# Spreading state parameters over the partitions by TensorE products instead of broadcast transfers

**Profile.** How to read it: one execution, slowest core, us unless ns; L and a number is a source line. 1 busy time by engine, 2 the same in 40 slices (tenths; PEclk the granted TensorE clock), 3 DMA queues, 4 the chain that set the end, 5 groups by cost and what they waited for, 6 DMA issues and landing times.

```text
span 466.7 us, 17093 instructions; the slowest of 8 cores (454.8 to 466.7 us)
## 1 busy us (share of the span) xinstructions
PE 388.3 (83%) x7977; PEld 357.4 (77%) x7977; DVE 182.8 (39%) x398; ACT 89.1 (19%) x129; POOL 59.7 (13%) x118
## 2 busy tenths in 40 slices
PE   2999999989999877987788797768979777888791
PEld 1888888878888877986677797757869777877790
DVE  2545051992421133576266088754612011001006
ACT  3546228650631411100000000000000000001003
POOL 4840683030000910000000000000000000000000
PEclk9999999999999988999999798999889889888997
DMA  7999799999999997999999988999999999999941
GB/s 211 284 304 335 220 314 295 310 281 281 276 292 299 288 276 233 289 279 322 322 304 307 278 250 288 328 333 303 296 296 318 318 325 318 335 304 307 285 166 56
DMA packets 38262, 133.31 MB, mean 286 GB/s; under 512 B 5408, under 2 KB 6432, under 8 KB 37936
## 3 DMA queue, kind: packets, MB, share of 16 engines
q1 hardware_dynamic: 37872, 128.00, 88.0%
q0 software_dynamic: 320, 4.23, 3.3%
HBM read 131.40 MB, written 0.81 MB: 283 GB/s over the span
## 4 chain that ended last, share of the span: by engine, by line
PE 75%; issue 13%; DVE 5%; DMA 4%; ACT 3%; SPq 0%; DVEq 0%
PE ps L668 53%; PE ps L521 5%; PE ps L523 5%; PE ps L522 5%; DMA raw<-in_w 2%; PE ps L607 2%; DMA raw<-in_xp 1%; DVE pw L940 1%; PE ps L625 1%; PE ps L677 1%; PE ps L635 1%; PE ps L537 1%; PE ps L591 1%; ACT L852 1%; DVE pw L938 1%
## 5 line engine op out<-in xcount | busy, mean ns | idle before, releaser
L668 PE MATMUL ps<-xo,raw 128*64 128x80 f32 (+1 forms) x4608 | 178.3, 237 | 27.7 <-issue 27.5
L668 PEld LDWEIGHTS ps<-xo,raw 128*64 128x64 f32 x4608 | 171.0, 140 | 35.1 <-issue 34.2
L668 PE MATMUL ps<-sgc,raw 128*64 128x80 f32 x1024 | 40.6, 241 | 8.3 <-issue 8.1
L668 PEld LDWEIGHTS ps<-sgc,raw 128*64 128x64 f32 x1024 | 38.9, 143 | 9.5 <-issue 9.0
L906 DVE TENSOR_TENSOR wl<-raw,wh 128x1024 fp32r<-128x1024 f32 x16 | 19.7, 1232 | 63.9 <-ACT wh L735 63.8
L521 PE MATMUL ps<-wh,xh 128*128 128x512 f32 x90 | 36.3, 404 | 1.8 <-DVE wl L906 1.8
L523 PE MATMUL ps<-wh,xl 128*128 128x512 f32 x90 | 35.5, 395 | 0.0
L522 PE MATMUL ps<-wl,xh 128*128 128x512 f32 x90 | 35.5, 394 | 0.0
L668 PE MATMUL ps<-ya,raw 128*64 128x80 f32 x512 | 22.0, 254 | 6.6 <-issue 6.4
L668 PEld LDWEIGHTS ps<-ya,raw 128*64 128x64 f32 x512 | 21.2, 155 | 7.2 <-issue 7.2
L977 DVE TENSOR_TENSOR wp<-ps,b_sm 128x256 f32<-128x256 f32 x24 | 9.4, 418 | 39.5 <-PE ps L607 39.5
(11 more groups left out here) (207 smaller groups left out, 421.9 us busy)
## 6 DMA issues: line engine op xcount, KB each, us to landing
raw<-in_w SPq DMA_DIRECT2D x232, 512.0 KB, 7.4
pw<-pk_dram POOLq DMA_DIRECT2D x2, 2048.0 KB, 15.1
raw<-in_xp SPq DMA_DIRECT2D x8, 384.0 KB, 10.6
xo<-in_xo SPq DMA_DIRECT2D x4, 260.0 KB, 9.5
out_y<-y_out SPq DMA_DIRECT2D x4, 160.0 KB, 1.8
b_sm<-in_b_sm SPq DMA_DIRECT2D x1, 512.0 KB, 7.5
c_sm<-in_c_sm SPq DMA_DIRECT2D x1, 512.0 KB, 7.5
out_st<-st_out SPq DMA_DIRECT2D x1, 96.0 KB, 6.6
```

Source lines behind the costliest of these rows:

```text
L668: ins = pe.matmul(out[at:at + WIDE, :], raw[:, slot, kk * P + at:kk * P + at + WIDE], src[:, first + kk, own], start=first + kk == 0, stop ...
```

**Starting point.**

| | before |
|---|---|
| median of 3 runs | 472.62 us (469.8 to 472.63) |
| the profiled execution | 468.48 us |
| its span, slowest core (core 7) | 466.7 us |
| spans of the eight cores | 454.8 to 466.7 us |
| PE / PEld busy | 388.3 / 357.4 us |
| DVE / ACT / POOL busy | 182.8 / 89.1 / 59.7 us |
| DMA moved | 133.31 MB, mean 286 GB/s |
| of it q0, GpSimd's queue | 4.23 MB, 3.3% of 16 engines' span |

**Reference program.**

```python
def ssm_branch(u, h0_re, h0_im, a_re, a_im, log_dt, b_re, b_im, c_re, c_im, d, w_glu):
    dt = jnp.exp(log_dt.astype(f32))[:, None]
    mag = jnp.exp(a_re * dt)
    ang = a_im * dt
    lam_re = mag * jnp.cos(ang)
    lam_im = mag * jnp.sin(ang)
    ...
    pw_re, pw_im, h_re, h_im = lax.associative_scan(
        _complex_scan_combine, (lam_re_t, lam_im_t, bu_re, bu_im), axis=1)
    ...
    y = jax.nn.gelu(y)
    y = y * jax.nn.sigmoid(y @ w_glu.astype(f32))

def hybrid_layer(x, ...):
    proj = jnp.einsum('bld,dn->bln', x, w_in)
    u_a, z_a, b_c, c_c, h_c, z_c, g_a, g_c = jnp.split(proj, SPLIT_POINTS, axis=-1)
    y_a, hr, hi = ssm_branch(u_a, ...)
    y_a = (y_a * jax.nn.silu(z_a)) @ w_out_a
    y_c, new_buf = conv_branch(b_c, c_c, h_c, conv_buf, conv_w)
    y_c = (y_c * jax.nn.silu(z_c)) @ w_out_c
    merged = jax.nn.sigmoid(g_a) * y_a + jax.nn.sigmoid(g_c) * y_c
    out = merged @ w_o
```

**Modification.** The two rows per pair are stored in HBM as three exact float32r parts each, and loaded to three partitions (48 KB a transfer). TensorE multiplies them, 512 columns at a time, by a 3 x 128 matrix of the exponents, so that the sum is already exponent times parameter, on all 128 partitions, in PSUM banks 2 and 3. Four steps of two products serve the magnitudes, four the angles; ScalarE's exponentials and VectorE's roundings read PSUM, and each step's products wait until the step before has been read. The work is placed at halves of its own (`MAGS_AT`, `ANGLES_AT`, `TURNS_AT`; `PER_SIDE` is 8), the `za` jobs move from banks 2 and 3 to banks 0 and 1, and one multiplication by `back` on VectorE is gone.

```diff
--- before.py
+++ after.py
@@ -141,7 +141,7 @@
         if e[0] == "start":
             i = e[1]
             begun = begun or i == late
-            choice = (2, 3) if JOBS[i][0] == "za" else range(SUM_BANK) if begun else (0, 1)
+            choice = range(SUM_BANK) if begun else (0, 1)
             bank[i] = min((b for b in choice if b not in busy), key=lambda b: ended[b])
             busy.add(bank[i])
         if e[0] == "end":
@@ -172,7 +172,11 @@
 
 
 PK_AT = U_HALVES[3]
-POWERS_AT = PER_SIDE + 3
+MAGS_AT = (PER_SIDE + 1, PER_SIDE + 3, PER_SIDE + 5, PER_SIDE + 8)
+ANGLES_AT = (PER_SIDE + 10, PER_SIDE + 13, PER_SIDE + 16, PER_SIDE + 19)
+TURNS_AT = PER_SIDE + 30
+POWER_BANK = 2
+PARTS = 3
 UT_AT = U_END + 5
 CZ_AT = U_END + 8
 BZ_AT = [U_END + 14, U_END + 20]
@@ -240,7 +244,8 @@
     taps = sb("taps", [P, KH, TAPS])
     before = sb("before", [P, KH, SEQS, HALO])
     trow = sb("trow", [P, 2, ROWS])
-    back = sb("back", [P, 1])
+    back = sb("back", [PARTS, P], F32R)
+    back_in = sb("back_in", [PARTS, P])
     mask = sb("mask", [P, 1])
     dvec = sb("dvec", [P, KH])
     par = sb("par", [P, 3, NPAIR])
@@ -252,7 +257,6 @@
                                            "t2", "inv", "s_t")}
     s_i = sb("s_i", [P, NPAIR], I32)
     pk = sb("pk", [P, 4, NPAIR])
-    pkT = sb("pkT", [2 * NPAIR, P])
     S = sb("S", [P, 2, NPAIR, NT])
     iv = sb("iv", [P, 2, NPAIR, 1 + SEQS])
     st_out = sb("st_out", [P, 2, NPAIR, 1 + SEQS])
@@ -290,7 +294,11 @@
     u_pre = r("u_pre", [P, NT, D_SSM])
     e0 = r.at
     pw = [r(f"pw{i}", [P, GROUPS * STATE]) for i in range(2)]
+    rows = [nc.alloc_sbuf_tensor_at(f"rows{i}", [PARTS, GROUPS * STATE], F32R, offset=e0 + 4 * i * GROUPS * STATE) for i in range(2)]
     f0 = r.at
+    small = Region(f0)
+    pkT = small("pkT", [2 * NPAIR, PARTS, P], F32R)
+    pk_rest = small("pk_rest", [2 * NPAIR, P])
     pt = [r(f"pt{i}", [P, PCOLS]) for i in range(2)]
     g0 = r.at
     sz = r("sz", [P, KH, ROWS])
@@ -355,7 +363,7 @@
 
 
     ps = nc.alloc_psum_tensor("ps", [P, 8, 512], F32)
-    pk_dram = nc.dram_tensor("pk_dram", [2 * NPAIR, P], F32, kind="Internal").ap()
+    pk_dram = nc.dram_tensor("pk_dram", [PARTS, 2 * NPAIR, P], F32, kind="Internal").ap()
 
     raw_loaded = [sem(f"raw_loaded{i}") for i in range(RING)]
     hi_ready = sem("hi_ready")
@@ -374,7 +382,9 @@
     pkT_ready = sem("pkT_ready")
     pk_stored = sem("pk_stored")
     rows_loaded = [sem(f"rows_loaded{i}") for i in range(2)]
+    mag_done = sem("mag_done")
     mag_ready = sem("mag_ready")
+    angle_done = sem("angle_done")
     turn_ready = sem("turn_ready")
     turn_sin = sem("turn_sin")
     pw_ready = sem("pw_ready")
@@ -457,6 +467,10 @@
 
         engine.wait_ge(lo_ready, LOW_AT[s])
 
+    def both_banks(t):
+
+        return t[:, POWER_BANK:POWER_BANK + 2, :].rearrange("p b n -> p (b n)")
+
     def wait_job(engine, i):
 
         engine.wait_ge(half_done, LAST_HALF[i])
@@ -484,7 +498,7 @@
                 if s == ("h", 0):
                     sp.dma_start(par[:, :, :], d["par"]).then_inc(par_loaded, 16)
                 if s == ("h", 3):
-                    for name, to in (("ident", ident[:, :]), ("h0", h0[:, :, :, :]), ("back", back[:, :]), ("mask", mask[:, :]),
+                    for name, to in (("ident", ident[:, :]), ("h0", h0[:, :, :, :]), ("back", back_in[:, :]), ("mask", mask[:, :]),
                                      ("trow", trow[:, :, :]), ("dvec", dvec[:, :]), ("b_sm", b_sm[:, :, :, :]),
                                      ("taps", taps[:, :, :]), ("before", before[:, :, :, :]), ("eps", eps[:, :]),
                                      ("ln", ln[:, :, :])):
@@ -567,13 +581,36 @@
                         ins = three(out, x_h, x_l, k, (h, kk), first, last)
                 ins.then_inc(half_done, 1)
 
+            def times_back(i, row, done):
+
+                for c in range(2 * i, 2 * i + 2):
+                    ins = pe.matmul(ps[:, POWER_BANK + c % 2, :], back[:, :], rows[row][:, c * COLS:(c + 1) * COLS],
+                                    start=True, stop=True)
+                ins.then_inc(done, 1)
+
             def ssm(h):
+                for i in range(4):
+                    if h == MAGS_AT[i]:
+
+                        if i == 0:
+                            pe.wait_ge(pkT_ready, 1)
+                            pe.wait_ge(rows_loaded[0], 16)
+                            pe.wait_ge(u_evac, NT + 1)
+                        else:
+                            pe.wait_ge(mag_ready, i)
+                        times_back(i, 0, mag_done)
+                    if h == ANGLES_AT[i]:
+
+                        if i == 0:
+                            pe.wait_ge(rows_loaded[1], 16)
+                            pe.wait_ge(mag_ready, 4)
+                        else:
+                            pe.wait_ge(turn_ready, i)
+                        times_back(i, 1, angle_done)
                 if h == UT_AT:
 
                     pe.wait_ge(u_evac, 2 * (NT + 1))
-                    for bank in (2, 3):
-
-                        pe.wait_ge(bank_free[bank], 1)
+                    pe.wait_ge(turn_ready, 4)
                     for kt in range(KH):
                         ins = pe.transpose(ps[:, 2 + kt // 4, kt % 4 * ROWS:(kt % 4 + 1) * ROWS],
                                            u_own[0:ROWS, kt * P:(kt + 1) * P], ident[0:ROWS, 0:ROWS])
@@ -741,10 +778,11 @@
                     act.activation(c_in[out][:, :], c_in[x][:, :], ACT.Sin, scale=scale).then_inc(sin_out, 1)
                 act.activation(c_in["mag2"][:, :], ad, ACT.Exp, scale=float(P)).then_inc(sin_out, 1)
 
-            def magnitudes():
-
-                act.wait_ge(rows_loaded[0], 16)
-                act.activation(pw[0][:, :], pw[0][:, :], ACT.Exp, scale=back[:, 0:1]).then_inc(mag_ready, 1)
+            def magnitudes(i):
+
+                cols = slice(i * PCOLS, (i + 1) * PCOLS)
+                act.wait_ge(mag_done, i + 1)
+                act.activation(pw[0][:, cols], both_banks(ps), ACT.Exp).then_inc(mag_ready, 1)
 
             def power_sines(i):
 
@@ -782,13 +820,13 @@
                     evacuate(1)
                 if h == 4:
                     compact_sines()
-                if h == POWERS_AT:
-                    magnitudes()
-                for i, at in enumerate((3, 6, 12, 15)):
-                    if h == POWERS_AT + at:
+                for i in range(4):
+                    if h == MAGS_AT[i] + 1:
+                        magnitudes(i)
+                    if h == ANGLES_AT[i] + 3:
                         power_sines(i)
-                for i, at in enumerate((28, 29, 30)):
-                    if h == POWERS_AT + at:
+                for i, at in enumerate((1, 2, 3)):
+                    if h == TURNS_AT + at:
                         own_sines(i)
                 if h == UT_AT + 1:
                     act.wait_ge(uT_done, 1)
@@ -915,7 +953,14 @@
 
             def rows_out():
                 dve.wait_ge(pkT_done, 1)
-                dve.tensor_copy(pkT[:, :], ps[0:2 * NPAIR, PK_BANK, 0:P]).then_inc(pkT_ready, 1)
+                x = ps[0:2 * NPAIR, PK_BANK, 0:P]
+                high, middle, low = (pkT[:, n, :] for n in range(PARTS))
+                dve.wait_ge(const_loaded, CONST_LOADS)
+                chain.mark(dve.tensor_copy(back[:, :], back_in[:, :]))
+                link(dve.tensor_copy(high, x))
+                link(tt(pk_rest[:, :], x, high.bitcast(F32), ALU.subtract))
+                link(dve.tensor_copy(middle, pk_rest[:, :]))
+                tt(low, pk_rest[:, :], middle.bitcast(F32), ALU.subtract).then_inc(pkT_ready, 1)
 
             def nearest_less(turns, whole):
 
@@ -925,16 +970,15 @@
             def power_turns(i):
 
                 cols = slice(i * PCOLS, (i + 1) * PCOLS)
-                if i == 0:
-                    dve.wait_ge(rows_loaded[1], 16)
-                    dve.wait_ge(const_loaded, CONST_LOADS)
-                link(ts(pw[1][:, cols], pw[1][:, cols], back[:, 0:1], None, ALU.mult))
-                nearest_less(pw[1][:, cols], pt[i % 2][:, :]).then_inc(turn_ready, 1)
+                x = both_banks(ps)
+                dve.wait_ge(angle_done, i + 1)
+                link(ts(pt[i % 2][:, :], x, MAGIC, None, ALU.add))
+                stt(pw[1][:, cols], pt[i % 2][:, :], MAGIC, x, ALU.subtract, ALU.subtract).then_inc(turn_ready, 1)
 
             def power_parts(i):
                 cols = slice(i * PCOLS, (i + 1) * PCOLS)
                 dve.wait_ge(turn_sin, 2 * (i + 1))
-                dve.wait_ge(mag_ready, 1)
+                dve.wait_ge(mag_ready, 4)
                 chain.mark(tt(pw[1][:, cols], pw[0][:, cols], pw[1][:, cols], ALU.mult))
                 link(ts(pt[i % 2][:, :], pt[i % 2][:, :], -2.0, 1.0, ALU.mult, ALU.add))
                 link(tt(pw[0][:, cols], pw[0][:, cols], pt[i % 2][:, :], ALU.mult))
@@ -1121,15 +1165,14 @@
                     inverse()
                 if h == PK_AT + 1:
                     rows_out()
```

(21 more changed lines are left out.)

**After the run.** Run time went up by 1.4%.

| | before | after |
|---|---|---|
| median of the runs | 472.6 us (469.8 to 472.63) | 479.12 us (477.85 to 489.51) |
| ratio to before, 95% interval | | 1.0144 (1.0094 to 1.0194) |
| the profiled execution | 468.48 us | 477.85 us |
| its slowest core (core 7 in both) | 466.7 us | 475.8 us |
| DMA moved, mean rate | 133.31 MB, 286 GB/s | 129.28 MB, 272 GB/s |

In some executions the cores of one die have a lower granted clock and take longer: the run of 489.51 us is one and is left out of the ratio, and in the experiments 20 of the 22 runs of the kernel before are such but only some of the others, so that differences of 2 or 3 us between medians are not settled there.

What follows compares the result with a forecast made beforehand. It took TensorE to bound the early stage and the weight stream the later one. Stream gain of 4.8 us less about 1.3 us for stalls and a filling ring gave 3.5 us: 469.1 us, range 463.5 to 475.5.

Steps and rivals of the forecast that it cites:

- the freed transfers: Early stage: removing 4.19 MB of broadcast, 15.1 us of DMA time, gains the weight stream at most 4.4 to 5.2 us.
- a wait of 20.0 us for a slot: SyncE, about 42.6 to 62.6 us: ring full, no weights could be asked for, so most of the broadcast used idle time.
- 4.8 us of gain: Weight stream, from broadcasts colliding with weights only at 62.6 to 68.4 us: 4.8 us counted as gained.
- the products: TensorE, early stage: 16 products at 0.23 us add 3.7 us, less 1.2 to 3 us that it idles there.
- the waits: TensorE, early stage: waits in program order for exponentials and roundings behind weight splits, 0 to 2 us of stalls.
- a later finish of the early stage costs nothing as long as the ring holds more landed weights: End of the early stage: TensorE's delay costs nothing if more weights have landed, so only the stream's gain counts.
- The counter-case that the prediction named: TensorE held at each of eight steps, ring full, outweighs the stream's gain: 476.5 us; slower by over 1% had 0.16.

**Why the prediction was wrong.**

The prediction was 469.1 us, 3.5 us faster, with a range up to 475.5. The kernel took 479.1 us, 6.5 us slower.

**The main cause.** The change delays TensorE in the early stage, in which TensorE is the bound: by the time of 16 added products, and by waits, since each step's products wait for steps of ScalarE and VectorE that stand behind weight splits in program order. On the slowest core it leaves this stage 11.8 us late. SyncE can ask for weights only as TensorE frees slots of the ring of eight, so the DMA engines idle for 29.7 us between 45 and 120 us instead of 4.8. That is more than the 15.1 us of work that the change took from them, and by 120 us some 3.4 MB fewer weights had landed. The stage behind is bound by the weight stream at a DMA share of 0.98, so what has not landed early is mostly paid at the end: 24.9 - 15.1 = 9.8 us by this account, where the span of that core grew by 9.1 us; by the mean of the eight cores it is 8.8 against 10.4, and three cores don't fit singly.

The test of it ran on another chip, where the kernel before takes 481.7 us and the change costs 3.2. Moving only the places of the steps in the changed kernel took its time from 484.9 to 479.5 us. By the mean of the eight cores it took away 2.1 of 3.4 us. So where the steps stand makes the larger part of the loss there; that the rest of the change costs nothing is not shown.

**Right in kind, too large in size: the freed transfers were worth little.** The prediction read from a wait of 20.0 us for a slot that the broadcasts ran while the ring was full, that only 4.4 to 5.2 us of them met weight traffic, and put 4.8 us of gain into its sum. With the broadcasts cut from 128 partitions to 3, the kernel before took 479.1 us instead of 481.6, 2.5 us less. With 4.0 MB of broadcasts put back that nobody reads, the changed kernel took 485.3 us; as it ran without them only on another chip, the cost is known no better than as between nothing and about 4 us. Nowhere was it near the 15.1 us that the bytes suggest.

**Wrong in size: the products.** They were priced at the pitch of a u half, 0.23 us, 3.7 us for 16, and then set against gaps that TensorE had there. A pair takes 0.65 to 0.74 us, 5.4 us for all: the first product after a straight half takes 0.43 us in the u halves too, and every pair holds one such first product.

**Wrong in size: the waits.** Stalls of TensorE for the exponentials and roundings were put at 0 to 2 us. They were 4.5 us, with 1.3 us more at a lower granted clock behind the longest. The prediction named splits ahead of the steps as the cause, but didn't put times to them. They could be read: the weights of half 22 can be asked for when half 14 ends, and took 10.3 us to land before; the exponential and the rounding behind it must be over when TensorE, one u half and a few straight halves later, wants the bank back. What it didn't name is VectorE's own work on earlier steps, 3.1 us ahead of the rounding that ended the longest wait.

**Wrong in kind: "a later finish of the early stage costs nothing as long as the ring holds more landed weights".** This is the step that turned the sign: it let the products count for nothing in the sum. A ring of eight slots gives back only what it can hold beyond what it held before. Measured, 2.7 of 11.8 us came back. While TensorE was late, the transfers stopped, and the stream that bounds the later stage fell behind by about the same time. The sum should have treated TensorE's delay and DMA idle time as one account: idle after, less idle before, less work removed.

**The counter-case that the prediction named** was close: TensorE held at the steps with the ring full, 3.7 us of products and 5 us of stalls outweighing the gain, 476.5 us. It had the mechanism and fell 2.6 us short of 479.1; what failed was the weight given to it, 0.16 for slower by over 1%.

**A rival that is not settled:** the time of the products by itself. Added to the kernel before on ready operands, with no waits, they gave 479.5 us against 481.6 on one chip and 484.2 against 481.7 on another, where the changed kernel takes 484.9. On cores 6 and 7 there, the slowest with the products, they made the last u half 6.0 and 6.5 us late, where the whole change makes it 5.7 and 7.5. They act by the same path, a late TensorE ahead of a full ring. How the loss from 472.6 to 479.1 us divides between products, waits and clock is read from the trace only, 5.4, 4.5 and 1.3 us of the delay on core 7, and not tested on that chip. Nor is it shown that the waits alone make the 5.4 us of the moved steps: on four cores a late split of 2.1 to 5.2 us took their place, and the last u half was only 0.8 to 2.3 us earlier.

**What to carry to other kernels.**

Removing transfers that run behind a full ring gains little, here 2.5 us for 15.1 us of DMA work; look first at whether the queue was waiting for slots. A delay of the engine that frees the slots stops the transfers too once the ring is full, and a later stage that is bound by those transfers gives little of it back (2.7 of 11.8 us). When a step is split into pieces that pass through three engines, place each piece by when the loads and the work that stand ahead of it on every engine can be over, not by the length of the piece.

**What the runs showed of the hardware.**

The 512 KB weight load of half 22 took 7.88 us from a freed slot to landing while the DMA engines were at 0.55 to 0.79 (the windows from 60 to 90 us), and 10.28 us before, with the engines at 0.98 to 1.00: in this pair of loads, less traffic shortened it by a quarter only.

VectorE's addition of a constant took 1225 ns from two PSUM banks and 694 ns from SBUF, for the same 128 x 1024 words. The Trainium skill (VectorE: DVE Perf Modes, section "Why PSUM operands drop a tier") says that a PSUM operand caps fp32 at the basic rate; the trace agrees, at a ratio of 1.77. It took back most of what the dropped multiplication of 748 to 754 ns saved, so a step on VectorE shrank only from 2.67 to 2.45 us.

The same program got different clocks on different chips. In the trace of before on the chip where it takes 472.6 us, all eight cores kept 1.00 from 45 to 160 us. On another, where it takes 481.7 us, core 0 had 0.92, 0.89, 0.88 and 0.93 in the four windows from 60 to 120 us with TensorE busy for all of each. There, in the changed kernel with its steps moved, core 6 had 0.81 from 105 to 120 us; its products of 512 columns in the u halves took 433 ns at the median, against 394 for core 7 of the changed kernel where that takes 479.1 us. The difference between the chips is larger than the change itself, so only runs of one chip can be compared. Even on one chip the clock moved: that core 0 had 1.00 in all four windows with 16 products added to the kernel before.
